# Tile 1's input loaded at once, later loads held back, in a hybrid mixer block on eight cores

## The chip, the cores and the metric

The kernel runs on the 8 cores of one Trainium2 chip. Each core computes two of the sixteen sequences, with all weights; the cores do not talk to each other. A core has TensorE (PE: matmuls, with its weight loads shown as PEld), VectorE (DVE), ScalarE (ACT), GpSimd (POOL) and SyncE (SP), and 16 DMA engines. The metric is the device time of the slowest core, in microseconds (us).

## The reference

For each sequence of 2048 frames and 1024 channels, with its conditioning vector c:

```
mod = silu(c) @ w_ada + b_ada            -> shift, scale, gate
h   = rmsnorm(x, g_norm) * (1 + scale) + shift
z   = h @ w_in                           -> B, C, V, G | RV, RG | MA, MB
A:  u = conv3(C * V);          y_a = (B * u * silu(G)) @ sc_w_out
B:  v = conv4(RV);  r, i = sigmoid(block-diagonal gates of v)
    recurrence a_t, b_t over frames;  y_b = (h_t * silu(RG)) @ rg_w_out
merged = sigmoid(MA + bm0) * y_a + sigmoid(MB + bm1) * y_b
out = rmsnorm(x + gate * (merged @ w_out), g_final)
```

## The kernel before, in words

A core has 8 tiles of 512 frames (TT), four per sequence. Channels lie on partitions in the projections, frames along the free axis. A matmul is 128x128 weights by 128x512 of bf16 data. The work of a tile i is cut into items, and the strings H0, H2, MIXR, MIXA and LAST list them in the order in which they are recorded; TensorE runs them in exactly this order.

- **P(i,s)** (`it_P`, line 521) loads 128 frames of x from DRAM as f32 (`load_x`, line 506, through one of three buffers xb), squares and sums them on ScalarE (L516), makes the scale (L517 on VectorE, L518 on GpSimd) and writes the scaled bf16 rows xn with VectorE (L526). Tile 0's xn lies in sgb, tile 1's in merged.
- **T(i,q)** (`it_T`, line 528) transposes two blocks of 128 channels of xn into the two halves of one PSUM bank, pst (L536), and ScalarE writes them as hT[i%2], with the adaLN scale and shift (L542). Every projection reads all of hT (`zmm`, L555).
- **ADA(q)** (line 876) are small products of the conditioning vector with a quarter of w_ada; scale and shift of T(.,q) come from it, in prm (adaB[q]).
- **A(i,j), B(i,j)** are the two halves of mixer A's channel block j (of 8); **R(i,j)** the two projections of mixer B's block j (of 10), **G(i,j)** its gates (L654) and recurrence, which ends in prg[i%2][j] on VectorE (L690).
- **Z(i,j), Y(i,j)** are the merge gates and the two output projections (L716, L724); L735 adds them into merged. **L(i,s)** loads x again, **O(i,s)** multiplies by w_out (L759), VectorE evacuates it to one of two halves of vbuf (L765), adds x, norms it (L825) and stores it (L827). At the start lines 833 to 855 use vbuf's first rows for an identity and for ones (line 852 reads these).
- **GATE** (L902) makes the broadcast gate rows, from two more pieces of w_ada and a row loaded into an xb buffer.

In H0 and H2 small letters are items of tile 1, so tiles 0 and 1 are worked on together and six pieces of mixer A's weights serve both. In H0, T means tile 1; in H2, P and T mean tile 2, and Z, Y, L, O tile 0.

**Weights** come in pieces of 128 partitions by 4096 bf16 (4352 for the merge), into a ring of five slots and three lent buffers (slot 5 is half of prg, 6 is merged, 7 is gatebc). `pump` (line 447) starts the next piece in order of use whenever a slot is free. The first time, a piece is read as f32 from DRAM and cast on the way; only GpSimd's queue does that (L469), and these loads are strictly in order. The first use of a piece also records a save of the bf16 piece to DRAM (wsc, L483) on SP's queue, and later tiles reload it from there (L473).

**Who runs when.** The class `Sched` records operations with their buffers and then plans each engine's stream: `schedule` (line 106) simulates all engines with assumed durations and DMA rates and picks, for the engines other than TensorE, the ready operation that can start first, then the one with the earlier due time. `emit` writes the streams with semaphore waits; each engine, and SP's DMA queue too, then works strictly in its stream's order. Line 522 makes the first tile-1 load wait until adaB[2] is written.

Of the kernel before, what the change touches and what calls it, by code (L numbers as in the profile page):

```python
# [5 lines left out]
F32 = mybir.dt.float32  # L6
# [6 lines left out]
D = 1024  # L13
# [39 lines left out]

class Sched:
# [42 lines left out]
    def dma(self, e, fn, reads=(), writes=(), track=None, nbytes=1 << 20):  # L97
# [6 lines left out]
        return self._record(e, fn, reads, writes, 0.35 if e == "sp" else 0.8, 1.5, nbytes, tb.dsem[e])  # L104

    def schedule(self):
        ops = self.ops
        n = len(ops)
        left = [len(o.raw) + len(o.order) for o in ops]
        users = [[] for _ in range(n)]  # L110
        for o in ops:
# [159 lines left out]
H0 = ("P0 P1 P2 P3 A0 T0 T1 B0 T2 T3 a0 b0 A1 B1 a1 b1 R0 R1 A2 B2 a2 b2 A3 B3 R2 G0 a3 b3 R3 G1 R4 G2 A4 B4 R5 G3 a4 b4 R6 G4 "  # L271
      "A5 B5 R7 G5 a5 b5 R8 G6 A6 B6 R9 G7 A7 B7 G8 G9")
# [46 lines left out]
def build_nc():  # L319
# [18 lines left out]
    def sbs(n, shape, dtype, name):  # L338
        return [sb(shape, dtype, f"{name}{k}") for k in range(n)], [S.buf(f"{name}{k}") for k in range(n)]
# [6 lines left out]
    xbuf, xbufB = sbs(NXB, [128, D], F32, "xb")
    gatebc = sb([128, 2, D], F32, "gatebc"); gatebcB = S.buf("gatebc")
# [155 lines left out]
        st_ctr[0] += 1  # L503
        return k, statB[k]

    def load_x(i, s, after=()):
        xb, xbB = next_xb()
        r0 = i * TT + s * 128
        S.dma("sp", lambda e: e.dma_start(out=xb[:], in_=x_d[r0:r0 + 128, :]), reads=after, writes=[xbB], track=xbB,
              nbytes=1 << 19)  # L510
        return xb, xbB

    def rstd_of(src, srcB, dump, dumpB):
# [4 lines left out]
        pool(lambda e: e.tensor_tensor(out=st, in0=st, in1=mhalf[:], op=ALU.pow), [colB, constB], [colB], 1.0)  # L518
        return st, colB

    def it_P(i, s):
        xb, xbB = load_x(i, s, [adaB[X1_AT]] if i == 1 else [])
        xn_, xnB = xn_of(i)
        assert i < 2 or sgown[(xn_at[i] + s) % NSG] in gdone
        st, colB = rstd_of(xb[:], [xbB], xn_[s], xnB[s])
        dve(lambda e: e.tensor_scalar(out=xn_[s], in0=xb[:], scalar1=st, scalar2=None, op0=ALU.mult), [xbB, colB], xnB[s], 0.75)  # L526

    def it_T(i, q):
        b = i // 4
        h = i % 2  # L530

        def tr(e):
            for kl in range(2):
                kc = 2 * q + kl
                for s in range(4):
                    ins = e.transpose(out=pst[:, kl, s * 128:(s + 1) * 128], in_=xn_[s][:, kc * 128:(kc + 1) * 128], identity=ident[:])  # L536
            return ins
        xn_, xnB = xn_of(i)
        S.op("pe", tr, reads=[b for s in range(4) for b in xnB[s]] + [identB], writes=[pstB], dur=0.9, lat=0.25)
        for kl in range(2):  # L540
            kc = 2 * q + kl
            act((lambda e, kl=kl, kc=kc: e.activation(out=hT[h][:, kc, :], in_=pst[:, kl, :], func=AF.Identity,  # L542
                                                      scale=prm[:, Q_G + 8 * b + kc:Q_G + 8 * b + kc + 1],
                                                      bias=prm[:, Q_SH + 8 * b + kc:Q_SH + 8 * b + kc + 1])),
                [pstB, adaB[q]], [hTB[h]], 2, True)

    def zmm(i, key, off, stride):
        w, wB = get(key)
# [3 lines left out]
        def f(e):  # L552
# [488 lines left out]
```

How the kernel before makes its waits and increments, by code:

```python
            def body(engine):  # L205
                seen = {}
                def need(tokens):
                    want = {}
                    for sem, val in tokens:
                        if seen.get(sem, 0) < val and want.get(sem, 0) < val:
                            want[sem] = val
                    for sem, val in want.items():
                        seen[sem] = val
                        engine.wait_ge(sched.semobj[sem], val)
                for i in streams[e]:
                    o = ops[i]
                    need([ops[d].pos for d in sorted(o.raw)]
                         + [ops[d].pos for d in sorted(o.order) if e != "pe" or ops[d].e != e])
                    o.fn(engine).then_inc(sched.semobj[o.pos[0]], 16 if o.dsem is not None else 1)
                if e == "sp":
                    need([o.pos for o in last])
```

## Time and profile before

| what | us |
|---|---|
| median of 3 runs | 1504.46 (1504.42 to 1505.37) |
| the profiled execution | 1506.31 |
| its span, slowest core (core 0) | 1504.6 |
| spans of the eight cores | 1493.7 to 1504.6 |
| TensorE busy | 1418.4 (94%) |
| VectorE, ScalarE, GpSimd busy | 981.4, 887.1, 282.5 |

The span runs from the first to the last instruction of a core. "Busy" for PE counts overlapping matmuls once. In the slices one digit is a fortieth of the span (37.6 us) in tenths. A row of the timeline gives start, duration, engine and line, what is written from what, how many, and in brackets the idle time before it with what ended it. Buffer numbers are left out of names: ring_s is any of the ring's slots, prg_s and gatebc_s are the lent ones.

### The profile page before, as it was taken

The page shows a single profiled execution, that of the slowest core. Times are in us where ns is not written, and L with a number is a line of the kernel's source. Part 1 is how long each engine was busy: PE and PEld are TensorE (multiplying, and loading weights), DVE is VectorE, ACT ScalarE, POOL GpSimd, SP SyncE. Part 2 cuts the span into 40 slices and gives each one's busy share as a digit, 9 for nine tenths or more (in the row PEclk, how much of TensorE's full clock was granted, in tenths as well). Part 3 has the DMA queues.
Part 4 walks back from the last instruction along what each step waited for, and adds up shares of the span by engine and source line. Part 5 has one row for each costly group of instructions (what it writes and reads, how often), then busy time and mean ns, then how long its engine had stood idle before and what let it go on. Part 6 is the DMA issues. An engine that isn't in the chain of part 4 may idle for free.

```text
span 1504.6 us, 22689 instructions; the slowest of 8 cores (1493.7 to 1504.6 us)
## 1 busy us (share of the span) xinstructions
PE 1418.4 (94%) x6715; PEld 654.4 (43%) x6848; DVE 981.4 (65%) x1435; ACT 887.1 (59%) x1321; POOL 282.5 (19%) x548
## 2 busy tenths in 40 slices
PE   1399999998999999999999999999999999999996
PEld 1144444434444444444444444444444444444443
DVE  2256887765686855777576865768557775768514
ACT  3335887863687347864488446873478645883221
POOL 2011122331132111220112101221112201121013
PEclk9899999999999999999999999999999999999999
DMA  9999868889789653446434553455534464345521
GB/s 176 219 223 208 214 123 173 137 208 247 204 190 300 197 175 116 170 157 211 152 120 168 205 183 121 142 199 194 174 116 172 161 209 157 119 141 182 182 85 71
DMA packets 47416, 259.65 MB, mean 173 GB/s; under 512 B 4800, under 2 KB 4928, under 8 KB 27584
## 3 DMA queue, kind: packets, MB, share of 16 engines
q1 hardware_dynamic: 36720, 216.64, 41.8%
q0 software_dynamic: 10576, 41.55, 17.9%
q8 instruction: 58, 0.95, 0.3%
q14 instruction: 62, 0.51, 0.1%
HBM read 260.40 MB, written 39.32 MB: 199 GB/s over the span
## 4 chain that ended last, share of the span: by engine, by line
PE 89%; DMA 7%; issue 1%; DVE 1%; ACT 1%; POOL 0%; POOLq 0%; DVEq 0%; SPq 0%; ACTq 0%
PE bank L555 60%; PE bank L724 9%; PE bank L716 7%; PE bank L654 6%; PE bank L759 6%; DMA ring_s<-wada 3%; DMA xb_s<-x 2%; DMA ring_s<-wm 1%; PE pst L536 1%; DMA out<-vbuf_s 0%; PE bank L791 0%; PE bank L916 0%; ACT hT_s L542 0%; DVE vbuf_s L765 0%; POOL ring_s L469 0%
## 5 line engine op out<-in xcount | busy, mean ns | idle before, releaser
L555 PE MATMUL bank<-hT_s,ring_s 128*128 128x512 bf16 x4009 | 899.2, 379 | 10.4 <-DVE vbuf_s L765 5.4
L555 PEld LDWEIGHTS bank<-hT_s,ring_s 128*128 128x128 bf16 x4096 | 400.4, 98 | 487.5 <-issue 8.2
L627 DVE SCALAR_TENSOR_TENSOR vbuf_s<-rbuf_s,cst_s,vbuf_s 128x512 f32<-128x512 f32 x240 | 178.8, 747 | 82.2 <-POOL rbuf_s L624 66.4
L724 PE MATMUL bank<-prg_s,ring_s 128*128 128x512 bf16 x632 | 148.0, 379 | 0.4
L735 POOL TENSOR_TENSOR merged_s<-ubuf_s,gbuf_s 128x512 bf16<-128x512 f32 x64 | 87.1, 1361 | 283.2 <-DVE gbuf_s L733 241.7
L574 ACT ACTIVATE pbuf_s<-bank 128x512 f32<-128x512 f32 x64 | 38.2, 596 | 167.5 <-PE bank L555 166.8
L759 PE MATMUL bank<-wout_s,merged_s 128*128 128x512 bf16 x471 | 108.2, 379 | 0.7
L687 DVE TENSOR_TENSOR_SCAN trb_s<-ab_s,hst_s,tib_s 128x512 f32<-128x512 f32 x80 | 106.2, 1336 | 0.0
L716 PE MATMUL bank<-pa_s,ring_s 128*128 128x512 bf16 x435 | 104.7, 379 | 0.7
L654 PE MATMUL bank<-vb_s,wg_s 128*128 128x512 bf16 x410 | 102.0, 379 | 0.3
L623 ACT ACTIVATE vbuf_s<-bank,cst_s 128x512 f32<-128x512 f32 x80 | 61.9, 775 | 67.5 <-PE bank L555 67.3
L668 DVE SCALAR_TENSOR_TENSOR tib_s<-tib_s,vbuf_s 128x512 f32<-128x512 f32 x80 | 57.6, 721 | 59.9 <-ACT tib_s L661 59.9
L724 PEld LDWEIGHTS bank<-prg_s,ring_s 128*128 128x128 bf16 x640 | 62.7, 98 | 75.5
L578 ACT ACTIVATE ubuf_s<-pbuf_s,prm_s 128x512 f32<-128x512 f32 x64 | 51.8, 810 | 61.4 <-DVE pbuf_s L576 45.7
L731 DVE SCALAR_TENSOR_TENSOR ubuf_s<-ubuf_s,bank 128x512 f32<-128x512 f32 x64 | 43.8, 684 | 67.4 <-PE bank L716 66.8
L576 DVE TENSOR_TENSOR pbuf_s<-bank,pbuf_s 128x512 f32<-128x512 f32 x64 | 44.2, 690 | 61.7 <-PE bank L555 61.1
L699 ACT ACTIVATE ubuf_s<-bank,prm_s 128x512 f32<-128x512 f32 x64 | 44.0, 687 | 67.1 <-PE bank L555 64.6
L686 DVE TENSOR_TENSOR tib_s<-tib_s,trb_s 128x512 f32<-128x512 f32 x80 | 65.0, 853 | 26.8 <-ACT trb_s L675 26.8
L629 ACT ACTIVATE vb_s<-vbuf_s 128x512 bf16<-128x512 f32 x80 | 50.1, 628 | 44.9 <-DVE vbuf_s L627 43.6
L689 POOL COPY hst_s<-trb_s 128x1 f32<-128x1 f32 x80 | 45.0, 562 | 164.0 <-DVE trb_s L687 162.0
L542 ACT ACTIVATE hT_s<-pst,prm_s 128x512 bf16<-128x512 bf16 x64 | 49.6, 775 | 41.5 <-PE pst L536 38.8
L579 DVE SCALAR_TENSOR_TENSOR ubuf_s<-pbuf_s,prm_s,ubuf_s 128x512 f32<-128x512 f32 x64 | 47.9, 749 | 38.5 <-ACT ubuf_s L578 38.3
(118 smaller groups left out, 1626.4 us busy)
## 6 DMA issues: line engine op xcount, KB each, us to landing
ring_s<-wsc SPq DMA_DIRECT2D x85, 1024.0 KB, 5.1
ring_s<-wsc SPq DMA_DIRECT2D x48, 1088.0 KB, 5.0
xb_s<-x SPq DMA_DIRECT2D x64, 512.0 KB, 5.4
ring_s<-wm POOLq DMA_DIRECT2D x16, 1088.0 KB, 12.9
out<-vbuf_s SPq DMA_DIRECT2D x30, 512.0 KB, 5.4
wsc<-ring_s SPq DMA_DIRECT2D x8, 1088.0 KB, 5.2
ring_s<-wall POOLq DMA_DIRECT2D x8, 1024.0 KB, 45.5
wsc<-ring_s SPq DMA_DIRECT2D x8, 1024.0 KB, 12.8
```

Source lines behind the costliest of these rows:

```text
L555: ins = e.matmul(bk[:, :], lhsT=w[:, o:o + 128], rhs=hT[h][:, kc, :], start=(kc == 0), stop=(kc == 7))
L578: act(lambda e: e.activation(out=ub[:], in_=pb[:, 2:2 + TT], func=AF.Identity, scale=w2, bias=bia), [pbB, prmB], [ubB], 2)
L623: act(lambda e: e.activation(out=v_, in_=brv[:, :], func=AF.Identity, scale=w3, bias=bia), [brvB, cstB], [vB_], 2, True)
L627: dve((lambda e, t=t, w=w: e.scalar_tensor_tensor(out=v_, in0=rb_[:, t:t + TT], scalar=w, in1=v_, op0=ALU.mult, op1=ALU.add)), [rbB_, vB_, ...
L654: ins = e.matmul(bk[:, :], lhsT=wg[:, g, gi, :], rhs=rhs_l[t][:], start=(t == 0), stop=(t == len(prs) - 1))
L668: dve(lambda e: e.scalar_tensor_tensor(out=ti_[:], in0=ti_[:], scalar=1.0, in1=v_, op0=ALU.add, op1=ALU.mult), [tiB_, vB_], [tiB_])
L686: dve(lambda e: e.tensor_tensor(out=ti_[:], in0=ti_[:], in1=tr_[:], op=ALU.mult), [tiB_, trB_], [tiB_])
L687: dve(lambda e: e.tensor_tensor_scan(out=tr_[:], data0=a_[:], data1=ti_[:], initial=hst[:, j:j + 1], op0=ALU.mult, op1=ALU.add), [aB_, tiB ...
L716: ins = e.matmul(bya[:, :], lhsT=w[:, o:o + 128], rhs=pa[:, kc, :], start=(kc == 0), stop=(kc == 7))
L724: ins = e.matmul(byb[:, :], lhsT=w[:, o:o + 128], rhs=prg[:, h, kc, :], start=(kc == 0), stop=(kc == NRC - 1))
L735: pool(lambda e: e.tensor_tensor(out=merged[:, j, :], in0=ga_[:], in1=gb_[:], op=ALU.add), [gaB_, gbB_], [mergedB[j]] + ([lentB[1]] if i = ...
L759: ins = e.matmul(bk[:, :], lhsT=merged[:, kc, s * 128:(s + 1) * 128], rhs=wout[:, kc, hh * 512:(hh + 1) * 512], start=(kc == 0), stop=(kc ...
```

## The change

All eight x tiles of tiles 0 and 1 get a place of their own at the start: tile 0's fourth goes to sgb, tile 1's to the half of prg that tile 0 will fill later and to vbuf. T of tile 1 stands ahead of A0 in H0. The x loads of tile 2 and the row load of GATE name prg[0][7] as read, so they wait for its writer. The two small constants get the earliest due time. hT is tracked by 8 buffers instead of one. For tiles 0 and 1 a T writes two different banks, and the second is evacuated by VectorE. In H2 the last items of tile 1 are spread between those of tile 0's output.

```
+HOLD = 7
-X1_AT = 2
@@ Sched.dma: new argument first=False, kept as o.first
@@ schedule, after the due times
+        for o in ops:
+            if o.first:
+                o.due = -1e6
@@
-H0 = ("P0 P1 P2 P3 A0 T0 T1 B0 T2 T3 a0 b0 A1 B1 a1 b1 ...
+H0 = ("P0 P1 P2 P3 T0 T1 T2 T3 A0 B0 a0 b0 A1 B1 a1 b1 ...
 H2 = ("... P3 Y7 "
-      "a6 b6 L0 O0 T0 a7 T1 b7 L1 O1 L2 T2 O2 T3 L3 O3")
+      "L0 a6 O0 T0 L1 b6 O1 T1 L2 a7 O2 T2 L3 O3 T3 b7")
@@
+    hTB = [[S.buf(f"hT{h}k{k}") for k in range(8)] for h in range(2)]
@@ load_x
-        S.dma("sp", ..., reads=after, writes=[xbB], track=xbB, nbytes=1 << 19)
+        S.dma("sp", ..., reads=[prgB[0][HOLD]] if i == 2 else [], writes=[xbB], track=xbB, nbytes=1 << 19)
+    x1f = prg[:, 0, 0:8, :].rearrange("p j t -> p (j t)").bitcast(F32)
     def it_P(i, s):
-        xb, xbB = load_x(i, s, [adaB[X1_AT]] if i == 1 else [])
+        if i == 1:
+            if s < 2:
+                xb, xbB = x1f[:, s * D:s * D + D], prgB[0][4 * s:4 * s + 4]
+            else:
+                xb, xbB = vbuf[:, 2 * s - 4:2 * s - 2, :].rearrange("p k t -> p (k t)"), vbufB[2 * s - 4:2 * s - 2]
+            r0 = i * TT + s * 128
+            S.dma("sp", lambda e: e.dma_start(out=xb, in_=x_d[r0:r0 + 128, :]), writes=xbB, track=xbB[0], nbytes=1 << 19)
+        elif i == 0 and s == 3:
+            xb, xbB = sgb[:, 4:6, :].rearrange("p k t -> p (k t)"), sgbB[4:6]
+            S.dma("sp", lambda e: e.dma_start(out=xb, in_=x_d[384:512, :]), writes=xbB, track=xbB[0], nbytes=1 << 19)
+        else:
+            xb, xbB = load_x(i, s)
+            xb, xbB = xb[:], [xbB]
@@ it_T
+        if i < 2:
+            bk, bkB = nb()
+            ps = [(pst[:, 0, :], pstB), (bk[:, 0:TT // 2].bitcast(BF16), bkB)]
+        else:
+            ps = [(pst[:, 0, :], pstB), (pst[:, 1, :], pstB)]
-        S.op("pe", tr, reads=..., writes=[pstB], dur=0.9, lat=0.25)
+        for kls in ([(0,), (1,)] if i < 2 else [(0, 1)]):
+            S.op("pe", (lambda e, kls=kls: tr(e, kls)), reads=xnR, writes=[ps[kls[0]][1]], dur=0.45 * len(kls), lat=0.25)
         for kl in range(2):
+            if i < 2 and kl:
+                dve((lambda e, ...: e.tensor_scalar(out=hT[h][:, kc, :], in0=src, scalar1=gsc, scalar2=gsh,
+                                                    op0=ALU.mult, op1=ALU.add)), [srcB, adaB[q]], [hTB[h][kc]])
+            else:
+                act((lambda e, ...: e.activation(out=hT[h][:, kc, :], in_=src, func=AF.Identity, scale=gsc, bias=gsh)),
+                    [srcB, adaB[q]], [hTB[h][kc]], 2, True)
@@ zmm
-        S.op("pe", f, reads=[wB, hTB[h]], writes=[bkB], dur=8 * MM, lat=0.25)
+        S.op("pe", f, reads=[wB] + hTB[h], writes=[bkB], dur=8 * MM, lat=0.25)
@@ prologue: the loads of cst and ctt
+        ..., first=True)
@@ it_GATE: the load of the row
-        S.dma("sp", ..., writes=[xbB], nbytes=1 << 19)
+        S.dma("sp", ..., reads=[prgB[0][HOLD]], writes=[xbB], track=xbB, nbytes=1 << 19)
```

## Rows read from the trace of the kernel before

**Rows 1.** The page: DMA share in 40 slices; the merge pieces' cast loads, us to landing

```profile
DMA  9999868889789653446434553455534464345521
...
ring_s<-wm POOLq DMA_DIRECT2D x16, 1088.0 KB, 12.9
```

**Rows 2.** TensorE's timeline, 0 to 80 us

```profile
38.43 0.99 PE L884 MATMUL bank<-slb_s,ring_s 128*128 128x2 bf16 x32 [3.86 <-DMA ring_s<-wada]
...
47.94 4.63 PE L555 MATMUL bank<-hT_s,prg_s 128*128 128x512 bf16 x15 [7.64 <-ACT hT_s L542]
64.49 1.01 PE L536 MATMUL pst<-ident_s,merged_s 128*128 128x128 bf16 x8 [11.93 <-DVE merged_s L526]
67.39 1.01 PE L536 MATMUL pst<-ident_s,merged_s 128*128 128x128 bf16 x8 [1.89 <-ACT hT_s L542]
...
78.36 8.22 PE L555 MATMUL bank<-hT_s,prg_s 128*128 128x512 bf16 x31 [2.27 <-ACT hT_s L542]
```

**Rows 3.** The chain that ended last, pieces in time: start, us, what

```profile
33.94 10.70 DMA xb_s<-x
47.79 13.08 DMA xb_s<-x
...
350.93 16.31 DMA ring_s<-wm
```

**Rows 4.** Single cast loads of line 469, each with its us to landing

```profile
L469 POOL DMA_DIRECT2D prg_s<-wall x1: 719/719/719, 5.3 to 5.3; - x1
...
DMA to landing us min/median/max: 41.6/41.6/41.6
...
L469 POOL DMA_DIRECT2D ring_s<-wall x1: 696/696/696, 40.0 to 40.0; - x1
...
DMA to landing us min/median/max: 75.9/75.9/75.9
...
L469 POOL DMA_DIRECT2D prg_s<-wall x1: 713/713/713, 87.1 to 87.1; - x1
...
DMA to landing us min/median/max: 47.4/47.4/47.4
```

**Rows 5.** Timeline of TensorE's weight loads (PEld): the first use of pieces

```profile
131.10 0.75 PEld L654 LDWEIGHTS bank<-vb_s,wg_s 128*128 128x128 bf16 x4
...
148.37 6.79 PEld L555 LDWEIGHTS bank<-hT_s,prg_s 128*128 128x128 bf16 x32
...
214.84 17.15 PEld L555 LDWEIGHTS bank<-hT_s,ring_s 128*128 128x128 bf16 x80
...
249.51 3.15 PEld L555 LDWEIGHTS bank<-hT_s,ring_s 128*128 128x128 bf16 x16 [0.69 <-issue]
```

**Rows 6.** DMA queues, 0 to 100 us: packets, MB, share of 16 engines

```profile
q0 software_dynamic: 2807, 10.63, 66.3%
q1 hardware_dynamic: 2509, 10.56, 33.2%
```

**Rows 7.** TensorE's timeline, 310 to 384 us, core 0; last row core 5

```profile
323.04 5.30 PE L916 MATMUL bank<-ring_s,gfin_s 128*128 128x512 bf16 x16 [3.41 <-DMA ring_s<-wada]
...
361.48 8.80 PE L555 MATMUL bank<-hT_s,ring_s 128*128 128x512 bf16 x40
375.70 2.72 PE L555 MATMUL bank<-hT_s,ring_s 128*128 128x512 bf16 x6 [5.43 <-DVE vbuf_s L765]
...
372.92 3.57 PE L555 MATMUL bank<-hT_s,ring_s 128*128 128x512 bf16 x8 [3.42 <-DVE vbuf_s L765]
```

**Rows 8.** Timelines of SP's queue (reloads, save) and of VectorE

```profile
189.83 72.37 SPq L473 DMA_DIRECT2D ring_s<-wsc  x5
...
367.30 0.32 SPq L483 DMA_DIRECT2D wsc<-ring_s  x1
...
218.01 0.68 DVE L690 TENSOR_TENSOR prg_s<-trb_s,sgb_s 128x512 bf16<-128x512 f32 x1
...
374.87 1.29 DVE L765 TENSOR_TENSOR vbuf_s<-bank,gatebc_s 128x512 f32<-128x512 f32 x2 [8.28 <-DMA out<-vbuf_s]
```

More of the change, by code:

```diff
@@ L43 @@
 class Op:
-    __slots__ = ("idx", "e", "fn", "raw", "order", "dur", "lat", "nbytes", "dsem", "pos", "fin", "due")
+    __slots__ = ("idx", "e", "fn", "raw", "order", "dur", "lat", "nbytes", "dsem", "pos", "fin", "due", "first")
     def __init__(self, idx, e, fn, dur, lat, nbytes, dsem):
@@ L51, in __init__ @@
         self.due = None
+        self.first = False
 class Sched:
@@ L95, in op, with dma @@
         return self._record(e, fn, reads, writes, dur, lat)
-    def dma(self, e, fn, reads=(), writes=(), track=None, nbytes=1 << 20):
+    def dma(self, e, fn, reads=(), writes=(), track=None, nbytes=1 << 20, first=False):
         tb = track or (writes[0] if writes else reads[0])
@@ L103, in dma @@
             self.semobj[tb.dsem[e]] = self.nc.alloc_semaphore(tb.dsem[e])
-        return self._record(e, fn, reads, writes, 0.35 if e == "sp" else 0.8, 1.5, nbytes, tb.dsem[e])
+        o = self._record(e, fn, reads, writes, 0.35 if e == "sp" else 0.8, 1.5, nbytes, tb.dsem[e])
+        o.first = first
+        return o
     def schedule(self):
@@ L269 @@
 NCST = 168
-H0 = ("P0 P1 P2 P3 A0 T0 T1 B0 T2 T3 a0 b0 A1 B1 a1 b1 R0 R1 A2 B2 a2 b2 A3 B3 R2 G0 a3 b3 R3 G1 R4 G2 A4 B4 R5 G3 a4 b4 R6 G4 "
+H0 = ("P0 P1 P2 P3 T0 T1 T2 T3 A0 B0 a0 b0 A1 B1 a1 b1 R0 R1 A2 B2 a2 b2 A3 B3 R2 G0 a3 b3 R3 G1 R4 G2 A4 B4 R5 G3 a4 b4 R6 G4 "
       "A5 B5 R7 G5 a5 b5 R8 G6 A6 B6 R9 G7 A7 B7 G8 G9")
 H2 = ("r0 r1 Z0 r2 Z1 Y0 g0 r3 Y1 g1 r4 Z2 g2 Y2 r5 Z3 g3 r6 Y3 g4 Z4 r7 g5 Y4 r8 Z5 g6 Y5 r9 Z6 g7 P0 P1 Y6 g8 V0 Z7 P2 g9 V1 P3 Y7 "
-      "a6 b6 L0 O0 T0 a7 T1 b7 L1 O1 L2 T2 O2 T3 L3 O3")
+      "L0 a6 O0 T0 L1 b6 O1 T1 L2 a7 O2 T2 L3 O3 T3 b7")
 MIXR = ("R0 R1 Z0 Y0 R2 Z1 G0 R3 Y1 G1 R4 Z2 G2 Y2 R5 Z3 G3 R6 Y3 G4 Z4 R7 G5 Y4 R8 Z5 G6 Y5 R9 Z6 G7 P0 P1 Y6 G8 Z7 P2 G9 P3 Y7")
@@ L504, in next_stat, with load_x @@
         return k, statB[k]
-    def load_x(i, s, after=()):
+    def load_x(i, s):
         xb, xbB = next_xb()
         r0 = i * TT + s * 128
-        S.dma("sp", lambda e: e.dma_start(out=xb[:], in_=x_d[r0:r0 + 128, :]), reads=after, writes=[xbB], track=xbB,
-              nbytes=1 << 19)
+        S.dma("sp", lambda e: e.dma_start(out=xb[:], in_=x_d[r0:r0 + 128, :]), reads=[prgB[0][HOLD]] if i == 2 else [],
+              writes=[xbB], track=xbB, nbytes=1 << 19)
         return xb, xbB
@@ L519, in rstd_of @@
         return st, colB
+    x1f = prg[:, 0, 0:8, :].rearrange("p j t -> p (j t)").bitcast(F32)
     def it_P(i, s):
-        xb, xbB = load_x(i, s, [adaB[X1_AT]] if i == 1 else [])
+        if i == 1:
[4 more added lines that the diff above has]
+            r0 = i * TT + s * 128
+            S.dma("sp", lambda e: e.dma_start(out=xb, in_=x_d[r0:r0 + 128, :]), writes=xbB, track=xbB[0],
+                  nbytes=1 << 19)
+        elif i == 0 and s == 3:
[4 more added lines that the diff above has]
+            xb, xbB = xb[:], [xbB]
         xn_, xnB = xn_of(i)
         assert i < 2 or sgown[(xn_at[i] + s) % NSG] in gdone
-        st, colB = rstd_of(xb[:], [xbB], xn_[s], xnB[s])
-        dve(lambda e: e.tensor_scalar(out=xn_[s], in0=xb[:], scalar1=st, scalar2=None, op0=ALU.mult), [xbB, colB], xnB[s], 0.75)
+        st, colB = rstd_of(xb, xbB, xn_[s], xnB[s])
+        dve(lambda e: e.tensor_scalar(out=xn_[s], in0=xb, scalar1=st, scalar2=None, op0=ALU.mult), xbB + [colB], xnB[s], 0.75)
     def it_T(i, q):
@@ L530, in it_T, with tr @@
         h = i % 2
-        def tr(e):
-            for kl in range(2):
-                kc = 2 * q + kl
+        xn_, xnB = xn_of(i)
+        xnR = [b for s in range(4) for b in xnB[s]] + [identB]
+        if i < 2:
[3 more added lines that the diff above has]
+            ps = [(pst[:, 0, :], pstB), (pst[:, 1, :], pstB)]
+        def tr(e, kls):
+            for kl in kls:
                 for s in range(4):
-                    ins = e.transpose(out=pst[:, kl, s * 128:(s + 1) * 128], in_=xn_[s][:, kc * 128:(kc + 1) * 128], identity=ident[:])
-            return ins
@@ L538, in it_T @@
-        xn_, xnB = xn_of(i)
-        S.op("pe", tr, reads=[b for s in range(4) for b in xnB[s]] + [identB], writes=[pstB], dur=0.9, lat=0.25)
+                    ins = e.transpose(out=ps[kl][0][:, s * 128:(s + 1) * 128],
+                                      in_=xn_[s][:, (2 * q + kl) * 128:(2 * q + kl + 1) * 128], identity=ident[:])
+            return ins
+        for kls in ([(0,), (1,)] if i < 2 else [(0, 1)]):
+            S.op("pe", (lambda e, kls=kls: tr(e, kls)), reads=xnR, writes=[ps[kls[0]][1]], dur=0.45 * len(kls), lat=0.25)
@@ L540, in it_T @@
         for kl in range(2):
             kc = 2 * q + kl
[L542 to L545, printed above, removed]
+            src, srcB = ps[kl]
+            gsc = prm[:, Q_G + 8 * b + kc:Q_G + 8 * b + kc + 1]
@@ new lines, in it_T @@
+            gsh = prm[:, Q_SH + 8 * b + kc:Q_SH + 8 * b + kc + 1]
+            if i < 2 and kl:
+                dve((lambda e, src=src, kc=kc, gsc=gsc, gsh=gsh: e.tensor_scalar(out=hT[h][:, kc, :], in0=src, scalar1=gsc,
+                                                                                 scalar2=gsh, op0=ALU.mult, op1=ALU.add)),
+                    [srcB, adaB[q]], [hTB[h][kc]])
+            else:
+                act((lambda e, src=src, kc=kc, gsc=gsc, gsh=gsh: e.activation(out=hT[h][:, kc, :], in_=src, func=AF.Identity,
+                                                                              scale=gsc, bias=gsh)),
+                    [srcB, adaB[q]], [hTB[h][kc]], 2, True)
@@ L829, in prologue @@
     def prologue():
-        S.dma("sp", lambda e: e.dma_start(out=cst[:], in_=cst_d), writes=[cstB], nbytes=1 << 16)
-        S.dma("sp", lambda e: e.dma_start(out=ctt[:], in_=ct_d), writes=[cttB], nbytes=1 << 13)
+        S.dma("sp", lambda e: e.dma_start(out=cst[:], in_=cst_d), writes=[cstB], nbytes=1 << 16, first=True)
+        S.dma("sp", lambda e: e.dma_start(out=ctt[:], in_=ct_d), writes=[cttB], nbytes=1 << 13, first=True)
         pool(lambda e: e.memset(identf, 0.0), [], [junkB])
@@ L904, in it_GATE @@
             xb, xbB = next_xb()
-            S.dma("sp", lambda e: e.dma_start(out=xb[:], in_=rows_d[:, 1024:2048]), writes=[xbB], nbytes=1 << 19)
+            S.dma("sp", lambda e: e.dma_start(out=xb[:], in_=rows_d[:, 1024:2048]), reads=[prgB[0][HOLD]], writes=[xbB],
+                  track=xbB, nbytes=1 << 19)
             gate_state["row"] = (xb, xbB)
```

## The prediction

> **What bounds the kernel now.** I began with the page's parts on slices and issues, then read TensorE's timeline, the chain of waits, the landing times of the weight loads and the first use of each weight, and last the other cores. TensorE is what ends last: it works nearly without a gap from 78.4 us to the end, apart from two holes near 320 and 370 us. So a saving counts if it moves that unbroken run forward or closes a hole.
>
> Before 78.4 us the reader is to see three things in TensorE's timeline [rows 2]. The last of the four adaLN products of the prologue waits for its weights until 38.4 us. A0 of tile 0 starts at 47.9. Then TensorE sits 11.9 us until tile 1's normalised x is there, at 64.5 us, transposes it in four steps held up by the evacuation of the one transpose buffer (1.89 us of idle time before a step), and goes on at 78.4 us. The chain [rows 3] says why x is late: its first tile of 128 rows is issued only at 33.94 (line 522 makes it wait for adaB[2]), the last one at 47.79, and they land at 44.6 and 60.9 us, one per 5.4 us ((60.9 - 44.6) / 3), because they share the DMA engines with the casting weight loads.
>
> The DMA engines are full over these slices [rows 1]. In the first 100 us the casting queue took 66.3% for 10.63 MB, that is 6.24 us per MB or 6.5 us for a piece of 1.05 MB; the plain queue took 33.2% for 10.56 MB, 3.14 us per MB, 1.65 us for an x tile of 0.52 MB and 3.3 us for a save of a piece [rows 6].
>
> **The start: when A0 can begin.** The eight x tiles of tiles 0 and 1 now go out together, ahead of everything else on the plain queue but the two small constants. At 5.4 us per tile, from about 2 us on, the eighth lands near 42 us (the first ones faster, while no weights flow yet). The tile that goes to the first half of vbuf must wait for VectorE to have read the ones there (line 852), but its turn in the queue comes only after seven others, so I count that wait at nothing; if it came late, it would add its whole delay to A0.
> By then the plain queue has moved 8 tiles instead of some 5, so the fourth adaLN piece comes 3 x 1.65 = 5 us later, near 43.5 instead of 38.4, and A0's piece, which landed at 5.3 + 41.6 = 46.9 [rows 4], near 50.5. Norm of the last x tile: about 3 us (square, two small steps, scaling), done at 45.5. Then T(1,0) to T(1,3), which H0 now puts ahead of A0: two banks and two engines for the evacuation make a step of about 0.5 us of transposes and 0.9 us of evacuation, 1.5 us, where it took 2.9 us (1.01 + 1.89) [rows 2]. VectorE's evacuation of a bf16 PSUM bank is not in the trace; I take it as ScalarE's, and between 0.5 and 1.5 us it moves A0 by -1 to +3 us. A0 starts at about 51.
> Before, A0 and B0 were done when the run began at 78.36; they are 32 matmuls of 0.216 us, 6.9 us, so the run starts in effect at 71.5. **TensorE is 20.4 us earlier** (bounds 14 to 22 by the above). The first matmuls run at half clock on both sides (31 in 8.22 us [rows 2]); that cancels. Constants first, and the move of tile 0's fourth x tile to sgb, act inside this; at 38 to 43 us the weights decide, so they are worth nothing by themselves.
>
> **The start: whether the weights follow.** The tightest piece is the one for R2 and R3. It is issued at 40.0 and lands 75.9 later, at 115.9 us [rows 4]. R2 ends where G0's loads begin, 131.10, so it began at 131.10 - 16 x 0.216 = 127.65 [rows 5]: 11.8 us of room. The casting queue is never empty up to it, so its landing is set by the work ahead of it. Two x tiles of tile 2 and the row for the gate product leave that stretch: 3 x 1.65 = 4.9 us. It lands at 111.0. TensorE would arrive at 127.65 - 20.4 = 107.3, so it waits 3.7 us there, and **16.7 us of the 20.4 are left**. After a hole of 3.41 us 16 matmuls took 5.30 us instead of 3.46 [rows 7]; I take those 1.8 us off as well: **14.9 us**. A0 may be up to 3.7 us later without loss, so the figure is robust on that side. The next one, A4's, lands at 87.1 + 47.4 = 134.5 for a use at 148.37 [rows 4, 5]: moved to 129.6 and 133.5, it still holds. It is issued behind its slot's last use, but the queue ahead stays full, so only work counts.
> Here a rule bears on the case that would cut this. The Trainium skill (DMA: Bandwidth & Descriptors, section "Issuing engines are not separate DMA queues") says that DMAs of all issuing engines end on the same 16 DMA engines and interleave. By it, loading x sooner only trades places, and the start would gain no more than the held-back bytes, 4.9 us, if the weights had no room. The trace agrees on the full engines [rows 1], but shows the 11.8 us of room, so I keep 14.9.
>
> **Where the held loads go.** They now wait for prg[0][7], written by VectorE just after prg[0][6] at 218.0 [rows 8], some 205 on the new clock. Nothing needs them for 50 us. But the 4.9 us of DMA work falls where the casting loads of tile 0's merge pieces (12.9 us each [rows 1]) are just in time: Z2 began at 249.51 after 0.69 us in which the weight loads stood idle [rows 5]. Bounds 0 and 4.9 us; most is absorbed in slack, I take **1.5 us of loss**.
>
> **The end of tile 0.** H2 now spreads a6, b6, a7, b7 between O0 to O3. Before, TensorE ran into a hole of 5.43 us at 370.3, waiting for O3's evacuation [rows 7], which waited until 374.87 for the store of O1 to leave vbuf. That store stood in SP's queue behind the save of a merge piece, which could issue only at 367.30 [rows 8], when that piece's cast load (issued 350.93, 16.31 us) was in [rows 3]. After the hole 15 matmuls up to 382.0 took 6.3 us instead of 3.2. Cost in all 8.5 us. New order, same durations: b6 moves behind T0 and a7 behind O1, so O1 ends at 346.3 instead of 353.7 on the old clock, its store issues near 355.5 and, at some 8 us, is done near 363; O3's evacuation needs 0.7 us; the bank is asked for at 366.8 (b7, R0 and half of R1 after O3). Room 3 us: the hole goes, **8.5 us**.
> What is late next: b7 is last now, so its slot comes free at 361.5 instead of 350.2 and the cast load of tile 1's second merge piece issues near 362.2. With 12.9 to 16.3 us it lands at 375 to 378.5; Z1 wants it at 361.5 + 17.7 = 379.2 (R0 and R1, Z0, Y0, R2: 82 matmuls). Room 0.7 to 4 us; bounds of the wait 0 and 4, I take **1 us**. The hole near 320 (3.41 us and its clock [rows 7]) is untouched.
>
> **Sum.** 14.9 - 1.5 + 8.5 - 1.0 = 20.9 us. The profiled execution took 1506.3 (span 1504.6 and 1.7 around it); it becomes 1485.4. The shown runs' median lies 1.85 below the profiled one: 1483.5. The slowest core has one of the larger holes at 370; core 5 (1501.8) lost 3.42 us and 8 slow matmuls in 3.57 [rows 7] there. So another core may be the slowest afterwards, 1 or 2 us above this sum for core 0; that is inside the range.
>
> **The rivals.**
> A. The start gives less: x lands late or the engines' order by the planner's model does not fit (a square of tile 1 queued on ScalarE ahead of tile 0's evacuations, say), so A0 starts at 57 or after. For: eight tiles queue at once, and all of tile 0 now waits for tile 1's last x. Against: 3.7 us of room at R2. With A0 at 60 the start gives 11.5, and the sum 17.5: 1487. With A0 at 65, 12: 1492.
> B. Tile 1's second merge piece takes the place of the hole at 370: 4 us of wait and 2 of slow clock instead of 1. Gain 16: 1488.5. For: its room is under 1 us at the longer landing. Against: the median landing.
> C. The weights have no room (the rule above): 4.9 + 8.5 - 2.5, gain 11: 1493.5. Against: rows 4 and 5.
> D. Slower: SP's queue is in order, and the planner places the held loads by its own estimate of when prg[0][7] is ready. If they stand ahead of the first reload for tile 1 (189.83 before [rows 8], 174 on the new clock), it issues at 205, lands 6 later and is wanted for R(1,0) at 214.84 - 16 = 199 [rows 5]: 12 us of wait, a gain of 9 left. From the point where the four saves before it stand behind them too, 13.2 us more, 25 in all and some for the later reloads, 28: 1511.5. Against: both stand in one simulated order, and in the trace prg[0][7] comes some 30 us after that reload.
> E. The order is as said but x was hidden anyway: no change. Against: 11.9 us of idle time before the merged_s transposes is plain in rows 2.
>
> **Numbers.** Forecast (1479 to 1488) 0.55; A 0.17; B 0.13; C 0.05; D 0.05; E 0.02; the last 0.03 for a gain above 26 us (no wait at R2, both holes gone). A measurement of this kernel can't tell less than 0.2%, 3 us, from no change. Faster 0.91, same 0.03, slower 0.06. Range 1475 to 1494.
>
> **What would show it.** Right: merged_s transposes of tile 1 between 43 and 52 us and no L555 matmul before them; a hole of 2 to 5 us before R2 near 107 to 111, ended by the DMA of a wall piece; no hole on VectorE's L765 near 350 to 360. Wrong: the first L555 after 58; a hole of over 2 us at Z1; TensorE waiting on a reload from wsc near 200; or the run still starting near 70.

## The result, and the profile after

The changed kernel took 1502.2 us (median of 11 runs on several chips) against 1505.4 for the kernel before (median of 9): the ratio is 0.9974, 95% interval 0.9964 to 0.9983, 3 to 4 us faster. Left out are one run of the changed kernel and three of the kernel before that fell in a slower state (1554.6 to 1781.4 us), in which TensorE's granted clock is lower on the cores of a die. I had predicted 21 us and given 1494 as the upper end. The profiled execution's spans lie from 1486.5 to 1498.5 us (core 1), against 1493.7 to 1504.6.

The head of the page after (busy time; tenths in 40 slices) differs in few places. In the row of PE the second slice rose from 3 to 6, since the start is earlier, and the seventh (225 to 262 us) fell from 9 to 7: there stands a new hole. The DMA engines are still at 9 in the first four slices and at 6 to 9 in the next nine:

```profile
span 1498.5 us, 22797 instructions; the slowest of 8 cores (1486.5 to 1498.5 us)
PE 1425.2 (95%) x6848; PEld 654.7 (44%) x6848; DVE 983.7 (66%) x1443; ACT 879.5 (59%) x1313; POOL 281.5 (19%) x548
PE   1699997998999999999999999999999999999997
DMA  9999887697889553546434553355534464345521
```

**TensorE's timeline after, core 1**, the answer to [rows 2 and 7]. In brackets stands the idle time before a row and what ended it:

```profile
46.05 0.99 PE L921 MATMUL bank<-slb_s,ring_s 128*128 128x2 bf16 x32 [7.66 <-DMA ring_s<-wada]
50.40 0.59 PE L565 MATMUL pst<-ident_s,sgb_s 128*128 128x128 bf16 x4 [3.35 <-ACT hT_s L580]
52.01 0.59 PE L565 MATMUL pst<-ident_s,merged_s 128*128 128x128 bf16 x4 [0.59 <-ACT hT_s L580]
...
57.92 16.40 PE L592 MATMUL bank<-hT_s,prg_s 128*128 128x512 bf16 x64
...
119.06 1.03 PE L691 MATMUL bank<-vb_s,wg_s 128*128 128x512 bf16 x4
...
245.32 6.18 PE L592 MATMUL bank<-hT_s,ring_s 128*128 128x512 bf16 x16 [8.26 <-DMA ring_s<-wm]
...
362.54 12.52 PE L592 MATMUL bank<-hT_s,ring_s 128*128 128x512 bf16 x48 [5.53 <-DVE vbuf_s L802]
```

A0 starts at 57.9 and what follows runs without a stop. G0, at 131.3 on core 0 before, is at 118.2 there now; over the eight cores its median went from 130.9 to 118.9: the start gained 12.0 us. Then come two holes. The one of 8.26 us before Z2 of tile 0 is new; the one that ends at 362.5 us, before the second half of R1 of tile 2, is the old one of [rows 7].

Who waits and for what on core 1, over its whole span (engine, line and tile, what ended the wait; us in total, how often, the longest):

```profile
PE bank L921 <- DMA ring_s<-wada: 28.2, 3, 17.4
PE pst L565 <- DVE sgb_s L548: 10.1, 1, 10.1
PE bank L592 <- DMA ring_s<-wm: 8.3, 1, 8.3
PE pst L565 <- ACT hT_s L580: 7.9, 7, 3.4
PE bank L592 <- DVE vbuf_s L802: 5.5, 1, 5.5
PE bank L954 <- DMA ring_s<-wada: 2.1, 1, 2.1
```

A hole's cost is its idle time and what the next matmuls took above 0.216 us each. With this, two cores (us; before and after):

| | core 0 before | after | core 1 before | after |
|---|---|---|---|---|
| G0 begins | 131.3 | 118.2 | 130.9 | 119.1 |
| hole before Z2 | 0 | 4.6 + 2.7 | 0 | 8.3 + 2.7 |
| hole at the gate product | 3.4 + 1.8 | 0 | 1.3 | 2.1 |
| hole at 350 to 376 | 5.4 + 3.1 | 5.9 + 3.1 | 4.2 + 1.6 | 5.5 + 2.2 |
| span | 1504.6 | 1492.9 | 1498.3 | 1498.5 |

Core 0 kept 13.1 - 7.3 + 5.2 - 0.5 = 10.5 (measured 11.7); core 1 kept 11.8 - 11.0 - 0.8 - 1.9 = -1.9 (measured -0.2). So core 1 lost the whole start, and it is now the slowest. On core 0 the row before Z2 names VectorE (tib_s) as what ended the wait, but the piece landed there at 240.4 us (issued 223.8, 16.6 to landing), and the matmuls began at 240.78: there too it was the weights. The wait stands on all eight cores, 2.8 to 8.9 us.

**Where Z2's weights are.** The piece's cast load is issued at the same place relative to TensorE as before (224.7 us; 236.5 before, 11.8 earlier), but took 20.3 us where core 1 needed 12.1 before. Its row, then that of the two x loads held back, both with their us to landing (the third held load, GATE's row, was issued at 211.81):

```profile
L476 POOL DMA_DIRECT2D ring_s<-wm x1: 699/699/699, 224.7 to 224.7; - x1
DMA to landing us min/median/max: 20.3/20.3/20.3
...
L516 SPq DMA_DIRECT2D xb_s<-x x2: 626/635/644, 212.2 to 212.9; - x2
DMA to landing us min/median/max: 21.9/24.5/27.2
```

Ahead of it in the casting queue stands w_out's load of 4 MB of f32, issued at 202.1, whose time to landing went from 26.2 to 30.9 us; beside it run a reload and the three loads let go at 211.8. So the piece took 8.2 us longer: 4.7 of them are w_out's delay, and the other 3.5 came after w_out had landed (233.0), while the held x loads (until about 240) and a second reload (232.4) were under way. How these share out the 3.5 no run shows. The stretches of core 1 after give length in us, busy time and instructions of PE, PEld, DVE, ACT and POOL, TensorE's granted clock, DMA share and GB/s. The DMA engines have room at 174 to 198 and none from 210 on:

```profile
174.00:186.00 12.00, 12.00 (x58) 5.42 (x56) 9.17 (x14) 10.82 (x16) 1.29 (x5) 1.00 0.63 208
186.00:198.00 12.00, 12.00 (x57) 5.46 (x56) 10.88 (x17) 7.98 (x13) 2.75 (x6) 1.00 0.69 155
198.00:210.00 12.00, 12.00 (x58) 5.42 (x56) 9.44 (x14) 11.62 (x18) 2.54 (x6) 1.00 0.90 180
210.00:222.00 12.00, 12.00 (x57) 5.42 (x56) 11.65 (x17) 10.56 (x16) 4.12 (x7) 1.00 1.00 200
222.00:234.00 12.00, 12.00 (x57) 5.49 (x56) 7.93 (x11) 5.94 (x10) 3.48 (x6) 1.00 1.03 239
```

Before, where TensorE was 12 us later, the stretches 222 to 234, 234 to 246 and 246 to 258 stood at 1.01, 0.99 and 0.85, so the held loads came on top of engines that were already nearly full. I had bounded the hold's cost at 4.9 us; what happened is that one queue's load waited behind another that had itself been slowed, and was slowed again after it.

**The hole at 357 us.** First SP's queue, then VectorE, core 1:

```profile
344.06 0.33 SPq L490 DMA_DIRECT2D wsc<-ring_s  x1
344.54 0.33 SPq L480 DMA_DIRECT2D ring_s<-wsc  x1
344.96 0.89 SPq L516 DMA_DIRECT2D xb_s<-x  x1
345.94 1.10 SPq L864 DMA_DIRECT2D out<-vbuf_s  x1
...
357.34 0.34 SPq L864 DMA_DIRECT2D out<-vbuf_s  x1
```

```profile
355.38 0.69 DVE L802 TENSOR_TENSOR vbuf_s<-bank,gatebc_s 128x512 f32<-128x512 f32 x1 [6.93 <-PE bank L592]
355.99 1.28 DVE L862 SCALAR_TENSOR_TENSOR vbuf_s<-vbuf_s,stat_s,gfin_s 128x1024 f32<-128x1024 f32 x1
...
361.23 1.29 DVE L802 TENSOR_TENSOR vbuf_s<-bank,gatebc_s 128x512 f32<-128x512 f32 x2
```

O0's store is issued 2 us after its rows are ready, right behind a save of 1.1 MB, a reload and an x load, and lands 9.3 us later, at 355.3. O2's evacuation (355.38) waits for it. The bracket on core 1 names a matmul, because a wait for several things is put down to the one that the profile shows last; on cores 0, 2, 5 and 7 the same row names the store itself. Core 0's:

```profile
348.90 0.69 DVE L802 TENSOR_TENSOR vbuf_s<-bank,gatebc_s 128x512 f32<-128x512 f32 x1 [7.30 <-DMA out<-vbuf_s]
```

VectorE's stream has O1's norm (L862) behind that evacuation, so O1's store goes out only at 357.34, and O3's evacuation ends at 362.5.

### The profile page after: what moved, and what is told of

The parts are those of the page before. It is cut to its first block, busy times and chain, and to the rows that moved or that the text cites. A ratio compares the mean times of both kernels' runs of the same rounds, so it can differ in the third digit from the quotient of the medians.

```text
span 1498.5 us, 22797 instructions; the slowest of 8 cores (1486.5 to 1498.5 us)
## 1 busy us (share of the span) xinstructions
PE 1425.2 (95%) x6848; PEld 654.7 (44%) x6848; DVE 983.7 (66%) x1443; ACT 879.5 (59%) x1313; POOL 281.5 (19%) x548
## 4 chain that ended last, share of the span: by engine, by line
PE 91%; DMA 7%; issue 1%; DVE 1%; ACT 0%; SPq 0%; DVEq 0%; POOL 0%; ACTq 0%; POOLq 0%
PE bank L592 61%; PE bank L761 9%; PE bank L753 7%; PE bank L796 6%; PE bank L691 6%; DMA vbuf_s<-x 2%; DMA ring_s<-wm 2%; DMA ring_s<-wada 1%; PE pst L565 1%; DMA out<-vbuf_s 1%; PE bank L828 0%; ACT hT_s L580 0%; PE bank L954 0%; DVE gfin_s L889 0%; DMA cst_s<-cst 0%
## 5 line engine op out<-in xcount | busy, mean ns | idle before, releaser
L592 PE MATMUL bank<-hT_s,ring_s 128*128 128x512 bf16 x4096 | 908.5, 380 | 13.8 <-DMA ring_s<-wm 8.3
L592 PEld LDWEIGHTS bank<-hT_s,ring_s 128*128 128x128 bf16 x4096 | 401.2, 98 | 497.9 <-issue 20.9
L724 DVE TENSOR_TENSOR_SCAN trb_s<-ab_s,hst_s,tib_s 128x512 f32<-128x512 f32 x80 | 107.3, 1351 | 0.0
L796 PEld LDWEIGHTS bank<-wout_s,merged_s 128*128 128x128 bf16 x484 | 46.9, 98 | 54.6
```

Of the source, the lines that this page charges most:

```text
L724: dve(lambda e: e.tensor_tensor_scan(out=tr_[:], data0=a_[:], data1=ti_[:], initial=hst[:, j:j + 1], op0=ALU.mult, op1=ALU.add), [aB_, tiB ...
L796: ins = e.matmul(bk[:, :], lhsT=merged[:, kc, s * 128:(s + 1) * 128], rhs=wout[:, kc, hh * 512:(hh + 1) * 512], start=(kc == 0), stop=(kc ...
```

## The experiments

Each ratio is to the kernel before, measured beside it on the same chip, with its 95% interval. The four runs from "without the hold" to "before, with the hold alone" were measured together, so were the next four, and so were the last four. Ratios from different sets can't be told apart within 0.2%. Nor can places in the profiles: with the same start G0 begins at a median of 118.9 us in the profile of the changed kernel, and at 119.6 to 120.9 in the seven profiles of the other sets that have the same start and one of the holds.

| run | ratio | interval |
|---|---|---|
| the changed kernel | 0.9974 | 0.9964 to 0.9983 |
| without the hold | 0.9952 | 0.9937 to 0.9968 |
| hold to merged[3] | 0.9956 | 0.9942 to 0.9970 |
| old end of H2 | 0.9955 | 0.9942 to 0.9968 |
| before, with the hold alone | 1.0045 | 1.0030 to 1.0061 |
| hold to prg[0][5] | 0.9948 | 0.9936 to 0.9960 |
| hold to prg[0][3] | 0.9926 | 0.9913 to 0.9938 |
| hold to prg[0][5], stores by ScalarE | 0.9940 | 0.9927 to 0.9953 |
| old head of H0 | 0.9988 | 0.9979 to 0.9997 |
| hold to prg[0][3], O2 and O3 in pa_0 | 0.9861 | 0.9848 to 0.9874 |
| start alone | 0.9953 | 0.9937 to 0.9968 |
| changed, O2 and O3 in pa_0 | 0.9910 | 0.9897 to 0.9922 |
| changed, ScalarE evacuates alone | 0.9974 | 0.9964 to 0.9984 |

**The hold alone, on the kernel before.**

```
-        S.dma("sp", ..., reads=after, writes=[xbB], ...)                       # load_x
+        S.dma("sp", ..., reads=[prgB[0][7]] if i == 2 else after, writes=[xbB], ...)
+        ... reads=[prgB[0][7]] ...                                             # the row of GATE
```

> The kernel before with the hold alone. H, if the held loads alone use up the lead of the merge pieces: a wait of 3 to 8 us before Z2 and 5 to 10 us slower than before, near 1511. Rival W: the hold needs the early start to do harm; within 1 us of before.

It makes the kernel before 0.45% slower, 6.8 us. The slowest core (3) shows the same hole as the changed kernel, and the piece takes the same 20 us to land, where it took 12.6 on that core before:

```profile
259.87 5.55 PE L555 MATMUL bank<-hT_s,ring_s 128*128 128x512 bf16 x16 [8.65 <-DMA ring_s<-wm]
```

```profile
L469 POOL DMA_DIRECT2D ring_s<-wm x1: 699/699/699, 238.8 to 238.8; - x1
DMA to landing us min/median/max: 20.7/20.7/20.7
```

All eight cores have it (4.2 to 10.0 us). G0 is no earlier (132.0 to 134.6; 129.4 to 131.8 before, in a profile from another set, which may be why it is even later), since nothing in the old start waited for the weights of R2. Theory H stands, W (that it needs the early start) falls.

**Without the hold.** In both places `reads=[prgB[0][HOLD]]` is taken out.

> The changed kernel without the hold: x of tile 2 and the gate row load as soon as their buffers are free. Theory H (the 1.57 MB of held loads, let go at 211.8 us, delay w_out's and the merge pieces' cast loads, which costs 8.3 us of wait before Z2 and some 2.7 us of slow clock): no wait before Z2 on core 1, cast load of that piece back from 20.3 to about 12 us; but the weights at the start come some 3 us later, a wait of 2 to 4 us before R2. Sum 5 to 9 us faster than the changed kernel, near 1494. Rival W (the start itself is to blame: TensorE 12 us earlier with the same bytes leaves the merge pieces no lead, held loads or not): the wait before Z2 stays at 5 us or more and the time does not fall below 1500.

```profile
123.93 6.06 PE L592 MATMUL bank<-hT_s,ring_s 128*128 128x512 bf16 x16 [6.83 <-DMA ring_s<-wall]
```

The wait before Z2 is gone on every core, and one of 3.4 to 7.3 us before R2 has come (the row is core 4's, the slowest). H is right on both waits, but put the second at 2 to 4 us and the gain over the changed kernel at 5 to 9; it is some 3. So the early start needs the hold, and the hold costs Z2: taking it out trades one wait for the other.

**The hold to another place.** `HOLD = 7` becomes 5 or 3, or both reads name mergedB[3].

> The changed kernel with the same loads held until merged[3] of tile 0 is written (near 250 us) instead of prg[0][7] (near 211). H: the wait before Z2 goes, the start keeps its 12 us, some 9 to 11 us faster than the changed kernel, near 1492. W: Z2 still waits 5 us or more, 1500 to 1503.

> The changed kernel with the held loads let go at prg[0][5] (near 190 us) instead of prg[0][7] (near 211). There the DMA share was 0.6 to 0.7, and w_out's load issues only at 201. Theory P (place: the loads cost only because they fall into the full stretch behind w_out): the wait before Z2 goes or falls under 2 us, no wait before R2 over 2 us, nothing new at the gate product; 8 to 11 us faster than the changed kernel, 0.985 to 0.989 of before. Rival B (bytes: the stretch up to 250 us is full whatever the place, so the wait only moves): 0.995 of before as the two kernels without the hold and with the late hold.

> The same with prg[0][3] (near 168 us), where the DMA engines are still full with the last projection pieces, which have 20 us of lead. P: as the run before, within 2 us of it, 0.985 to 0.990. B: 0.995.

Late (250 us): the wait before Z2 is at most 1.4 us, but the gate product now waits 1.9 to 5.7 us on every core; the time is only some 3 us better than the changed kernel, where H said 9 to 11. At prg[0][5]: waits before Z2 of 2.8 to 4.1 us are left on three cores, and some of up to 2.7 us stand near 214 to 222 us; by the time (0.9948) rival B is right, by the waits the truth lies between B and P. At prg[0][3]: the loads went out at 181 us, behind two saves on SP's queue, and filled the stretch that had been at 0.63 and 0.69:

```profile
174.00:186.00 12.00, 12.00 (x57) 5.42 (x56) 9.39 (x16) 11.36 (x17) 1.05 (x4) 1.00 0.89 239
186.00:198.00 12.00, 12.00 (x57) 5.46 (x56) 11.09 (x16) 7.47 (x12) 3.01 (x7) 1.00 1.00 273
```

The piece for Z2 took 11.6 us, and no core waits there above 1.4 us. The place decides, as P said. But the time is 0.9926, not P's 0.985 to 0.990: of the 11 us that core 1 had lost at Z2 some 7 came through, for the hole at 357 grew on some cores (3.6 to 8.4 us, against 3.6 to 5.9) and so did the wait at the gate product (up to 4.0). The slowest core (1):

```profile
360.58 13.06 PE L592 MATMUL bank<-hT_s,ring_s 128*128 128x512 bf16 x48 [8.44 <-DVE vbuf_s L802]
```

**The end of tile 0.** The old string of H2; the stores of tile 0 on ScalarE's queue (`S.dma("act" if i == 0 else "sp", ...)` at L864); and O2, O3 in another buffer:

```
+        if i == 0 and s >= 2:
+            t1 = pa_0[:, 4 * s - 8:4 * s - 4, :].rearrange("p k t -> p (k t)").bitcast(F32)
+            t1B = paB_0[4 * s - 8:4 * s - 4]
+            t1H = [t1B[0:2], t1B[2:4]]
```

> The changed kernel with the old end of H2 (a6 b6 L0 O0 T0 a7 ...). Theory S (the hole before R0/R1 near 357 us has moved from one place to another and costs the same: 5.5 us now, 5.4 before): within 2 us of the changed kernel. Rival: the new order does bring something, and the old one is 3 to 6 us slower.

> The kernel let go at prg[0][5], and the stores of tile 0 issued from ScalarE's queue instead of SP's. Theory Q (the hole near 357 us comes from O0's store, which goes out on SP's queue behind a save, a reload and an x load that were released with it, and lands 9 to 12 us later): the store lands in 3 to 6 us, the hole of 5 us goes, 3 to 7 us faster than with SP's queue. Rival: VectorE's own order (O2's evacuation ahead of O1's norm) makes the hole, it stays over 3 us.

> The changed kernel with O2 and O3 of tile 0 in pa_0 alone. V: the wait on L802 goes, the wait before Z2 (5 to 9 us) stays, 4 to 7 us faster than the changed kernel (0.9974 of before), 0.993 to 0.995. Rival as above: 0.997.

> The kernel let go at prg[0][3], and O2 and O3 of tile 0 write their rows to pa_0, which is idle there, instead of waiting for the halves of vbuf that O0's and O1's stores leave. Theory V (the hole of 4 to 8 us near 357 is the reuse of vbuf behind a store that lands 9 to 12 us after its issue): the wait on L802 goes on every core, 5 to 9 us faster than the run let go at prg[0][3] (0.9926 of before), so 0.987 to 0.989. Rival: another wait takes its place (a cast load of the merge piece for Z1, or ScalarE), 0.991 to 0.993.

The old end is no slower than the new (0.9955 beside 0.9974, from different sets; without the hold 0.9953 with the old end and 0.9952 with the new): its hole is 3.4 to 6.1 us where the new one's is 3.6 to 5.9. S had said within 2 us; the new order brings nothing. Whether it costs a little stays open. ScalarE's queue: the stores of O0 and O1 took 8.3 and 10.7 us all the same (core 1), and the time stayed within 0.1% of that with SP's queue, so Q falls. The hole moved: TensorE now waits for ScalarE, which near 376 us on core 0 waits for a store to leave vbuf. The longest wait of the slowest core (0):

```profile
PE bank L761 <- ACT vbuf_s L660: 5.6, 1, 5.6
```

With O2 and O3 in pa_0 there is no wait on this evacuation on any core, and nothing above 1.2 us took its place. The changed kernel became 0.6% faster by it, 9.6 us where V said 4 to 7, and with the hold to prg[0][3] the ratio is 0.9861 (V said 0.987 to 0.989): 1488.7 us against 1509.9 on that chip. This is the version that beats both kernels. That its 21 us equal what I had predicted of the change as it stood is chance: it takes two edits that the prediction did not have. On its slowest core (4) O0's store still takes 10.7 us, but O2's evacuation waits 0.91 us for its matmuls alone, and TensorE runs on after O3:

```profile
L869 SPq DMA_DIRECT2D out<-vbuf_s x1: 1112/1112/1112, 342.2 to 342.2; - x1
DMA to landing us min/median/max: 10.7/10.7/10.7
```

```profile
343.84 0.69 DVE L807 TENSOR_TENSOR pa_s<-bank,gatebc_s 128x512 f32<-128x512 f32 x1 [0.91 <-PE bank L801]
```

```profile
314.66 5.30 PE L959 MATMUL bank<-ring_s,gfin_s 128*128 128x512 bf16 x16 [4.11 <-DMA ring_s<-wada]
349.64 10.52 PE L592 MATMUL bank<-hT_s,ring_s 128*128 128x512 bf16 x48
```

The hole at the gate product (4.11 us here) is what is left.

**The start.** No hold and the old H2; the old head of H0 (`A0 T0 T1 B0 T2 T3 a0`); and `if i < 2 and kl:` made false, so that ScalarE evacuates both banks.

> The changed kernel without the hold and with the old end of H2: only the start's edits (x at once, T ahead, constants first, two engines for the evacuation). Theory F (weights have no more room: the three loads at the start cost the piece for R2 some 5 us): A0 near 58 us, a wait of 4 to 7 us before R2, no wait before Z2, G0 at 128 to 130 instead of 131, 0.995 to 0.997 of before. Rival: the start alone keeps 8 us or more, 0.992 or less.

> The changed kernel with the old head of H0 (A0 T0 T1 B0 T2 T3 a0 ...), all else as changed. Theory R (the piece for R2, landing at 114.9 for a use at 115.6, is what bounds the start now, not the place of the transposes): A0 starts near 52 instead of 57.9, but G0 still begins within 1 us of 119 and the time is the same within 2 us. Rival: T ahead of A0 brings or costs 3 us or more.

> The changed kernel with ScalarE alone evacuating the transposes of tiles 0 and 1 (two banks as changed). One step becomes some 2.2 us instead of 1.6: A0 at 60 to 61 instead of 58, G0 at 121 to 122 instead of 119, and 1 to 3 us slower than the changed kernel. Rival: the weights decide anyway, within 1 us.

Start alone: F is right, 3.0 to 7.1 us of wait before R2, G0 at 122.3 to 129.7 (median 127.2), no wait of this kind before Z2 (at most 1.0 us), and 0.9953. On the same chip G0 is at 120.5 with the hold and at 133.3 with the old start (the run with the hold alone), so some 6 of 13 us are left at G0. With the old head A0 starts at 54.0 (the slowest core's row below), not at 52, but the transposes then stop TensorE twice. G0 is at 120.8 to 123.2, median 121.8; in the three runs with T ahead that were measured with it (prg[0][5] twice, prg[0][3]) the medians are 120.4 to 120.9. So T ahead brings some 1 us at G0, about what R allowed, and the 2 us between 0.9988 and 0.9974 are no more than two sets can differ by. R is neither shown nor refuted.

```profile
54.02 5.87 PE L592 MATMUL bank<-hT_s,prg_s 128*128 128x512 bf16 x16 [0.91 <-DVE hT_s L576]
```

ScalarE alone: my 2.2 us per step was wrong. It is 1.6 us, as with two engines, and A0 is at 59.7 on the slowest core. The median of G0 is 120.3; with two engines on the same chip (the changed kernel with pa_0) it is 120.5. The ratio is that of the changed kernel. Core 5's step, with ScalarE writing both banks:

```profile
54.09 0.58 PE L565 MATMUL pst<-ident_s,merged_s 128*128 128x128 bf16 x4 [0.89 <-ACT hT_s L580]
54.47 0.63 PE L565 MATMUL bank<-ident_s,merged_s 128*128 128x128 bf16 x4
55.69 0.58 PE L565 MATMUL pst<-ident_s,merged_s 128*128 128x128 bf16 x4 [0.59 <-ACT hT_s L580]
```

So the second engine added nothing measurable. What shortened the step is, by these rows, the second bank: TensorE takes up the first again as soon as it alone is evacuated (0.78 us), and no longer after both halves (1.65 us before). T standing in one block is not needed for it: with the old head the second T of a pair follows the first by 1.4 us (59.72 and 61.13 on core 5; four transposes take 0.4 us there instead of 0.6). No run has one bank with the rest as changed.

## Why the prediction was wrong, by its own steps

**When A0 can begin: 51 predicted, 57.9 measured; 20.4 us predicted, 12.0 measured.** Two parts lie on the way to A0 on core 1. The last x tile was there at 45.8, not 42; its norm took the 3 us of the estimate, to 48.8. And an order of the kind I had named only under rival A, but on VectorE: its stream put the small steps of ADA(2) behind that norm (48.0), so T(0,2), transposed at 37.4, was evacuated at 49.5, T(0,3) waited 3.35 us for the bank, and T(1,0) came at 52.0. From there four steps of 1.6 to 1.9 us, 5.9 in all, as estimated. The fourth adaLN piece, used at 46.05 and not near 43.5, was late too but held up nothing. The slow clock of the first matmuls did not quite cancel: on core 0 the 64 matmuls after took some 2.1 us more than at full clock, the 31 before 1.4. This is rival A's case (A0 at 57.0 to 59.6 on the eight cores), and its figure for the start, 11.5 us, is close to what came.

**Whether the weights follow: 111.0 predicted for the piece of R2, 114.9 measured** (49.7 + 65.2), for a use at 115.6. TensorE came 8.3 us later than I thought (107.3) and the piece 3.9 us later, so the wait of 3.7 us did not appear; 14.9 us became 12.0. That the piece was there in time is luck: TensorE's being late made up for it. The term that was off is the price of the held loads: taking out 1.57 MB bought 2.9 us on core 1 (117.8 before), not 4.9. The run without the hold shows the other side, a wait of up to 7.3 us before R2.

**Where the held loads go: 1.5 us predicted (0 to 4.9), 11.0 measured on core 1 and 7.3 on core 0.** This is the first of the two steps that failed. I had the row that warned (249.51, no room at Z2 [rows 5]) and wrote that most would be absorbed. I bounded the price by the loads' own DMA time and left out two things: the piece stands in order behind w_out's load, which the same loads delayed by 4.7 us, and a wait of this length brings 2.7 us of slow clock. With the 3.5 us that the piece lost after w_out's landing this is the 11. The run with the hold alone shows it without the rest: 6.8 us slower.

**The end of tile 0: 8.5 us gained predicted, nothing measured** (the hole costs 8.5 us before and 9.0 after on core 0, 5.8 and 7.7 on core 1). This is the second step that failed, and no smaller than the first. I found the old hole's nearest cause, a save ahead of O1's store, and moved O1 away from it. I did not follow the reuse one step further back, to O0's store and O2's evacuation, nor VectorE's order, in which O1's norm stands behind that evacuation. This row of VectorE's timeline before, core 0, shows it; I had not used it:

```profile
358.99 0.69 DVE L765 TENSOR_TENSOR vbuf_s<-bank,gatebc_s 128x512 f32<-128x512 f32 x1 [3.02 <-DMA out<-vbuf_s]
```

The pa_0 runs show that the reuse of vbuf, and not the order of items or the queue, is the cause.

**How the miss adds up.** On core 0 the gain is 10.5 us by the table instead of 20.9: the start is 1.8 short (13.1 for 14.9), the hold 5.8 (7.3 for 1.5), the end of tile 0 9.0 (-0.5 for 8.5), while the gate product gave 5.2 that I had not counted and Z1 the 1.0 that I had taken off. On core 1 it is -1.9: 3.1, 9.5 and 10.4 short, 0.8 lost at the gate product, 1.0 back at Z1. The experiments agree: mending the end of tile 0 alone is worth 9.6 us (0.9910), mending the hold's place alone 7 (0.9926), both together 17 (0.9861), each to within the 0.2%.

**What is late next at Z1: 1 us predicted, none seen.** Rival B did not occur. Nor did D: SP's held loads went out where they should. The rule that I weighed from the Trainium skill (DMA: Bandwidth & Descriptors, section "Issuing engines are not separate DMA queues": all DMAs share the same 16 engines) was a better guide to the held loads than my slack: by my reading of it the start can only trade places, and the runs without the hold, with the late hold and with prg[0][5] all ended within 0.1% of each other, 0.9948 to 0.9956, though each waits at another place. But it was not the whole: let go at prg[0][3], into the stretch that had room, the same bytes cost less (0.9926).

## What to carry to other kernels

Price a load that is moved into another stretch by who queues behind it there: the DMA share of that stretch, the room of the tightest piece, and the big transfer ahead of it in the same queue. Its own bytes are not a bound. When a hole is a buffer's reuse behind a store, look for an idle buffer before reordering work around it; the order moves the wait, the buffer removes it. And a gain at the start of a kernel that runs against full DMA engines has to be followed through each later first use, on the slowest core of each run, not on the one core that was profiled.

## What the runs showed of the hardware that I had not expected

O0's store of 0.52 MB took 8 to 12 us to land, whether it came from SP's queue (9.0 to 11.6 us on the eight cores of the changed kernel) or from ScalarE's (O0's and O1's 8.3 and 10.7 on core 1), while O1's, at 357.34 on core 1, took 2.6. What goes with it is how full the DMA engines were. On core 1 of the changed kernel their share is 1.00 and 0.99 in 345 to 350 and 350 to 355, and 0.43 in 355 to 360. A save and a reload just ahead are not needed: the store at 363.79 there had neither, met a share of 1.02 in 365 to 370, and took 10.4 us.

After the hole of 8.26 us 16 matmuls took 6.18 us (0.39 each, against 0.216). The granted clock was 1.00 in 234 to 240, 0.53 in 240 to 245, when TensorE stood idle, 0.50 in 245 to 250, which is the lower level of 1.2 GHz, and 1.00 again in 252 to 258. After shorter holes it varies: 3.61 us, as ever, after 2.11 us on the same core, but 5.30 after 1.99 us on core 2 of the run without the hold.
